# Expert loads moved ahead of the last merge weights in a one-core decoder layer, and a first refill in three parts

**Trace summary.** One profiled execution on the slowest core, in us unless ns is written; L12 is line 12 of the kernel. 1 busy time (PEld: TensorE's weight loads), 2 busy tenths in 40 slices (PEclk: granted clock), 3 DMA queues, 4 the chain that ended last, 5 costly groups with the idle time before them and its releaser, 6 DMA issues.

```text
span 680.2 us, 8423 instructions
## 1 busy us (share of the span) xinstructions
PE 625.5 (92%) x3536; PEld 422.3 (62%) x3536; DVE 239.9 (35%) x560; ACT 138.1 (20%) x351; POOL 9.7 (1%) x18
## 2 busy tenths in 40 slices
PE   8999999999999999999999999998876758987895
PEld 4688868855688888888888874644432313442344
DVE  2015345443396653545520112652231110212223
ACT  3114224223232215020120003210010001000234
POOL 1000000000000000100000000000000000000000
PEclk9999999999999999999999999999998979999898
DMA  9921363343312306306307859989999999999901
GB/s 376 418 83 72 124 236 136 124 188 124 124 31 95 124 0 248 124 1 247 124 1 316 380 215 425 429 345 422 427 429 419 430 423 427 420 427 422 419 24 62
DMA packets 16310, 167.70 MB, mean 247 GB/s; under 512 B 1808, under 2 KB 2320, under 8 KB 3728
## 3 DMA queue, kind: packets, MB, share of 16 engines
q1 hardware_dynamic: 16272, 167.15, 60.1%
HBM read 166.10 MB, written 1.05 MB: 246 GB/s over the span
## 4 chain that ended last, share of the span: by engine, by line
PE 84%; DMA 10%; DVE 3%; ACT 2%; issue 1%; SPq 0%; DVEq 0%; ACTq 0%
PE ps L596 81%; DMA s_work<-w_expert 6%; DMA s_wslot<-w_expert 3%; PE ps L694 1%; DVE s_x L2121 1%; PE ps L1116 0%; ACT s_kv_win L1516 0%; PE ps L620 0%; ACT s_work L1324 0%; PE ps L612 0%; ACT s_segments L1501 0%; DVE s_kv_win L2115 0%; ACT s_kv_win L1512 0%; ACT s_gth L1501 0%; PE ps L604 0%
## 5 line engine op out<-in xcount | busy, mean ns | idle before, releaser
L596 PE MATMUL ps<-s_aux,s_wslot 128*128 128x256 f32 (+1 forms) x1040 | 225.5, 380 | 0.6 <-ACT s_mid L1318 0.6
L596 PEld LDWEIGHTS ps<-s_aux,s_wslot 128*128 128x128 f32 (+1 forms) x1040 | 190.4, 188 | 29.8 <-issue 4.6
L596 PE MATMUL ps<-s_work 128*32 128x512 f32 (+10 forms) x296 | 65.4, 409 | 1.4 <-DVE s_work L1787 0.8
L596 PE MATMUL ps<-s_wslot,s_work 128*32 128x512 f32 (+1 forms) x304 | 60.2, 549 | 0.0
L596 PE MATMUL ps<-s_wslot,s_aux 128*128 128x512 f32 (+1 forms) x192 | 54.0, 435 | 0.5 <-DVE s_aux L1602 0.4
L596 PE MATMUL ps<-s_segments,s_work 128*128 128x64 f32 (+3 forms) x92 | 30.1, 446 | 17.6 <-DVE s_x L2121 9.2
L2121 DVE TENSOR_TENSOR s_x<-s_x,ps 128x1024 f32<-128x1024 f32 x14 | 17.1, 1221 | 76.0 <-PE ps L596 76.0
L596 PE MATMUL ps<-s_mid,s_wslot 128*128 128x256 f32 x192 | 43.3, 380 | 0.0
L596 PEld LDWEIGHTS ps<-s_wslot,s_aux 128*128 128x128 f32 x192 | 28.8, 191 | 21.2 <-issue 20.4
L596 PEld LDWEIGHTS ps<-s_mid,s_wslot 128*128 128x128 f32 x192 | 36.3, 190 | 6.5 <-issue 1.8
L596 PE MATMUL ps<-s_aux,s_work 128*32 128x512 f32 x80 | 35.3, 594 | 3.2 <-DMA s_work<-w_expert 3.2
(11 more groups left out here) (352 smaller groups left out, 648.0 us busy)
## 6 DMA issues: line engine op xcount, KB each, us to landing
s_wslot<-w_expert SPq DMA_DIRECT2D x13, 2048.0 KB, 13.3
s_wslot<-w_expert SPq DMA_DIRECT2D x19, 1024.0 KB, 16.4
s_wslot<-w_g SPq DMA_DIRECT2D x8, 2048.0 KB, 8.7
s_work<-w_expert SPq DMA_DIRECT2D x9, 1024.0 KB, 14.8
s_wslot<-w_b SPq DMA_DIRECT2D x4, 2048.0 KB, 8.4
s_work<-w_expert SPq DMA_DIRECT2D x4, 2048.0 KB, 21.2
s_aux<-w_expert SPq DMA_DIRECT2D x4, 2048.0 KB, 17.7
s_mid<-w_expert SPq DMA_DIRECT2D x4, 2048.0 KB, 16.8
```

The source lines that it names most:

```text
L596: return pe.matmul(out, lhsT, rhs, start=start, stop=stop, skip_group_check=True)
```

**Old kernel.**

| what | before |
|---|---|
| measured time, median of 3 (lowest to highest) | 681.79 us (681.16 to 682.55) |
| profiled execution, its own time / its span | 682.05 us / 680.2 us |
| TensorE matmul busy | 625.5 us, 92% |
| VectorE / ScalarE busy | 239.9 us / 138.1 us |
| DMA moved over the span | 167.70 MB, mean 247 GB/s |
| DMA rate, 450 to 640 us, in stretches of 10 and 20 us | 420 to 433 GB/s |
| DMA rate, 380 to 400 us | 214 GB/s |
| mean granted TensorE clock, share of full speed | 0.982 |
| TensorE's waits for expert loads | 16.2 us, all after 502 us |

**Task.**

```python
yp = jnp.einsum('nblc,nce->nble', ys, w_branch[i])
gates = jax.nn.sigmoid(seg['merge_gate'].reshape(B, L, N_BRANCH, D))
u = jnp.einsum('blne,nble->ble', gates, yp)
x = x + u @ w_out[i]
x = x + hier_moe(rmsnorm(x, g_ffn[i]), ...)       # D = 1024, 256 tokens
...
for g in range(MOE_GROUPS):                       # 4 groups of 8 experts, FF = 256
    sl = slice(g * 8, (g + 1) * 8)
    a = jnp.einsum('td,edf->tef', ht, w_gate[sl])
    h = jnp.einsum('td,edf->tef', ht, w_up[sl])
    out = out + jnp.einsum('tef,efd,te->td', jax.nn.silu(a) * h, w_down[sl], comb[:, sl])
```

**Patch.** Six loads move up in the queue. The down matrices of experts 1, 2, 4 and 6 and the second half of expert 3's gate/up are issued right after `w_wo1` and so before `wo0`; the second half of expert 5's gate/up is issued after `wo0`, at `yp_done` 12. The load of expert 3's gate/up is split in two for this. The first refill, of experts 7 to 10, is issued in a quarter, a quarter and a half in place of two halves, and `gu_half` counts both the first and the second quarter of `gate_up(0)`. The number of bytes is the same.

```diff
             load_gate_up(0)
             load_down(0)
             sp.dma_start(arena[:, 0:4096], a["w_wo1"]).then_inc(ld_wo1, 16)
+            load_down(1)
+            load_down(2)
+            load_down(4)
+            load_down(6)
+            sp.dma_start(aux[:, 2048:4096], w_exp[3, :, 2048:4096]).then_inc(ld_gu[0], 16)
             load(len(items) - 1)
+            sp.wait_ge(yp_done, 12)
+            sp.dma_start(mid[:, 2048:4096], w_exp[5, :, 2048:4096]).then_inc(ld_gu[1], 16)
             sp.wait_ge(g_done, 16)
             load_gate_up(1)
-            load_down(1)
             sp.wait_ge(yp_done, 16)
             load_gate_up(2)
-            load_down(2)
+            load_down(5)
             sp.wait_ge(u_done, 16)
-            load_gate_up(3)
+            sp.dma_start(aux[:, 0:2048], w_exp[3, :, 0:2048]).then_inc(ld_gu[0], 16)
             load_down(3)
-            sp.dma_start(mid[:, 2048:4096], w_exp[5, :, 2048:4096]).then_inc(ld_gu[1], 16)
-            load_down(5)
-            load_down(6)
             sp.wait_ge(wo_done, 3)
             load_gate_up(4)
-            load_down(4)
             sp.wait_ge(wo_done, 4)
             sp.dma_start(mid[:, 0:2048], w_exp[5, :, 0:2048]).then_inc(ld_gu[1], 16)
             load_gate_up(6)
-            for half in range(2):
-                sp.wait_ge(gu_done if half else gu_half, 1)
+            for part, (at, n) in enumerate(((0, 1024), (1024, 1024), (2048, 2048))):
+                sp.wait_ge(gu_done if part == 2 else gu_half, 1 if part == 2 else part + 1)
                 for e in HALVES:
-                    c = slice(2048 * half, 2048 * (half + 1))
-                    sp.dma_start(home(e)[:, c], w_exp[e, :, c]).then_inc(ld_gu[e // 4 % 2], 16)
+                    sp.dma_start(home(e)[:, at:at + n], w_exp[e, :, at:at + n]).then_inc(ld_gu[e // 4 % 2], 16)
...
-                return sum(2 if e in HALVES or e == 5 else 1 for e in range(EXPERTS) if e // 4 <= k and (e // 4) % 2 == k % 2)
+                return sum(3 if e in HALVES else 2 if e in (3, 5) else 1 for e in range(EXPERTS) if e // 4 <= k and (e // 4) % 2 == k % 2)
...
-                    if k == 0 and c == KD // 2 - 1:
+                    if k == 0 and c in (KD // 4 - 1, KD // 2 - 1):
                         last.then_inc(gu_half, 1)
```

**Forecast.** The prediction took TensorE as the bound up to about 502 us, then the stream of expert loads at about 425 GB/s. Its terms, +2.7 - 1.8 + 0.7 = +1.6 us, gave 683.4 us, between 681.3 and 684.8.

**Effect.** Change in run time: +0.75%.

| what | before | after |
|---|---|---|
| measured time, median of 6 | 681.95 us (680.62 to 682.55) | 686.75 us (685.0 to 688.5) |
| ratio, 95% interval | | 1.0075 (1.006 to 1.009) |
| profiled execution, its own time / its span | 682.05 / 680.2 us | 687.98 / 686.1 us |
| TensorE matmul busy | 625.5 us | 625.8 us |
| DMA moved, mean rate | 167.70 MB, 247 GB/s | 167.70 MB, 244 GB/s |

The account below looks back on a forecast made before the run.

Parts of the forecast that it names:

- The wait for wo0: At the output projection's first matmul: wo0 lands at 404.0 us behind 5 MiB more, so TensorE waits some 2.7 us.
- The slower clock behind the wait: In the output projection after the wait: no term given; all that TensorE triggers was to move as much as the wait.
- The earlier refill: At the first refill, during gate_up(0): waiting for a quarter and not half lets it start 1.8 us sooner, counted as -1.8.
- The pauses in the stream: At the expert loads issued at 474.24 us and perhaps the next quad: small pauses open, together some 0.7 us.

**Why the prediction was wrong.**

The prediction gave 683.4 us; the measured time is 686.75. It had the direction and the place right, and the size wrong. The main cause of the outcome is that the load of `wo0`, the first half of the output projection's weights, stands behind 5 MiB of expert loads in the one DMA queue and lands after TensorE wants it. With only the order turned round, `wo0` ahead of the five loads, the kernel took 681.8 us, the same as before (ratio 1.0001, 0.9992 to 1.0011), while with the early loads ahead of `wo0` and the old refill it took 686.29 us.

- **The wait for wo0: right in kind, a little small.** The prediction added 12.3 us for 5 MiB to a landing at 391.7 us, and got 404.0 and a wait of 2.7 us. The landing was at 404.78, the wait 3.1 us, and the projection started 3.3 us late.
- **The slower clock behind the wait: a missing term, and the first step that failed.** The prediction moved all that follows "as much" as the wait, so it put the clock behind the wait at nothing. But TensorE ran the first group of the projection, 16 matmuls in the trace, in 8.83 us in place of 7.03, at a granted clock of 0.59 in the first four microseconds. With three matmuls put into the wait the clock stayed at 1.00 and the same matmuls took 7.13 us. That kernel took 686.05 us, with an interval that overlaps the changed kernel's, so the clock's share is shown in the trace and not in the measured time. Wait and clock together made the projection end 5.1 us late (3.3 + 1.8), nearly twice the 2.7 us that were forecast.
- **The earlier refill, minus 1.8 us: issued, but not banked.** The prediction took the whole head start as gained. The refill was issued 1.7 us sooner after the start of the experts' work than before. Its last gate/up load landed at 473.98 us (issued 455.78, 18.2 us to landing), 5.7 us ahead of the next loads' issue at 479.64; before it was 469.11 (450.21 and 18.9), 5.1 us ahead of 474.24. Of 1.7 us some 0.5 were left, as the refill took 24.9 us from first issue to last landing and not 23.7, and none was left at the wait after 502 us, which was 23.00 us long against 23.05. The refill in three parts alone made the kernel of before no faster: 682.33 against 681.4 us. One reason is shown: the first 4 MiB came as eight loads of 512 KB with rows of 4 KB, and moved at 362 GB/s with the DMA engines as busy as at 425. Loads of that size at the old moment cost 1.3 us of time (682.83 against 681.55) and made the refill 0.8 us longer. The other 0.4 us of the refill, and where the last 0.5 us went, aren't settled.
- **The pauses in the stream, plus 0.7 us: not seen.** The prediction let TensorE fall 1.8 us behind the stream and expected the stream to run dry at the loads behind the second quad. In the changed kernel the DMA share is 0.99 to 1.03 in each stretch of ten microseconds from 460 to 640 us, so there is no pause worth naming. The head start being mostly lost, stream and TensorE came late together: the refill's last gate/up load landed 4.5 us late and the loads behind the second quad were issued 5.1 us late, both counted from the issue of `wo0`.

The sum that the runs support, up to the down loads issued at 502.42 us before: 3.3 us until the projection starts, 1.8 us by the clock, 0 net by the refill, 5.1 us. Against the forecast that is 0.6 us more for the wait, 1.8 us for the clock, 1.8 us for the refill and 0.7 us less for the pauses. The profiled execution ends 5.9 us late, 0.3 us of which was there before `wo0` was issued, and the medians differ by 4.8 us. The chance given to a slowdown by over 0.2% was 0.51, the largest of the three, but the range ended 2 us below the measured time because its two larger errors, the clock and the refill, had the same sign.

**What to carry to other kernels.**

A load put into idle time of a queue isn't free when something with a deadline is issued behind it: take the landing of that load, add the bytes moved ahead of it at the measured rate, and compare with the start of the instruction that reads it; here issuing `wo0` first brought back the whole 4.8 us. A wait of TensorE in a stretch that it bounds can cost more than its length, and should be priced with the slower matmuls behind it, here, by the trace, 3.1 us of wait and 1.8 us of clock. A head start won by cutting loads smaller must be checked at the landing of the last of them, not at the first issue.

**What the runs showed of the hardware that was not expected.**

- One wait of 3.1 us was enough to bring TensorE's granted clock down to 0.59 over the next 4.2 us; with three matmuls in the wait and 0.39 us of idle time left it stayed at 1.00.
- HBM loads of 512 KB in rows of 4 KB moved at 362 GB/s (changed kernel) and 384 GB/s (the same loads at the old moment), against 425 GB/s for 1 MiB in rows of 8 KB, with a DMA share of 0.99 to 1.01 in all three. A full DMA share doesn't mean full bandwidth. The Trainium skill, "DMA: Bandwidth & Descriptors", section "Specifications", gives 512 bytes as the least transfer for line rate. The rows here are eight times that, and these loads were still slower than those with rows of 8 KB; where the two differ, the measurement decides. Whether the row or the size of the load does it wasn't parted.
- Single DMA issues of SyncE took up to 3.87 us. In the kernel before, the single issues of expert loads between 360 and 460 us took 0.33 to 0.68 us. In the changed kernel single ones took 3.66 and 3.87 us:

```profile
364.67 2.63 SPq L518 DMA_DIRECT2D s_wslot<-w_expert  x3
367.34 3.66 SPq L518 DMA_DIRECT2D s_segments<-w_expert  x1
...
374.50 3.87 SPq L530 DMA_DIRECT2D s_mid<-w_expert  x1
```

It cost nothing here, since `wo0` was still issued at 374.13, when its slot came free. With `wo0` issued ahead of the five loads, single issues at the same place took at most 1.22 us. What makes the issue long wasn't tried.
